# Sample values of a paged differential attention: weighing on GpSimd and summing over pages on VectorE, with one TensorE matmul against ones per slab

## The edit

The value slab x is multiplied in place by GpSimd with its eight columns of `pTs`, spread over 128 columns each (`weigh`), in the order `VW_AT` within GpSimd's program. VectorE then sums it over the pages into `vsum` in steps 2, 4, 6 and 8, two slabs each (`VSUM_AT`), and frees the ring's buffer. TensorE sums `vsum` over the tokens with one matmul against a column of ones, in steps 3, 5, 7 and 9. SyncE issues the query rows ("Q") before the value slabs 6 and 7, where it issued them after. The work on the sample output moves one step on.

```diff
--- before.py
+++ after.py
@@ -1011,6 +1011,7 @@
         donst = al.take(2, P)
         donb, junk = al.take(P), al.take(P)
         vs8 = al.take(P)
+        vsum = al.take(2, P)
         qb = al.take(NS, P)
         gqb, gkb = al.take(64), al.take(64)
         sgf = al.take(1)
@@ -1043,6 +1044,7 @@
         d_t2, d_t2e = sem("d_t2"), sem("d_t2e")
         d_kld, d_vld = sems("d_kld", 2), sems("d_vld", 2)
         d_ku, d_vu = sem("d_ku"), sem("d_vu")
+        d_vw = sem("d_vw")
 
         d_sb, d_st, d_snm, d_sex, d_spc = sem("d_sb"), sem("d_st"), sem("d_snm"), sem("d_sex"), sem("d_spc")
         d_ssq, d_sfo = sem("d_ssq"), sem("d_sfo")
@@ -1056,7 +1058,7 @@
         d_kst, d_vst, d_sst, d_rows = sem("d_kst"), sem("d_vst"), sem("d_sst"), sem("d_rows")
         CREDITS += [(x, 1) for x in (d_qs, d_t3, d_ns, d_nr, d_nn, d_ng, d_tr, d_te, d_kn, d_t2, d_t2e, d_sb, d_st, d_snm, d_sex, d_spc, d_ssq, d_sfo,
                                      d_sc, d_mx, d_nm, d_ex, d_pc, d_o, d_sq, d_rs, d_on, d_th)]
-        CREDITS += [(x, 2) for x in (d_ku, d_vu)]
+        CREDITS += [(x, 2) for x in (d_ku, d_vu)] + [(d_vw, 1)]
         CREDITS += [(x, 16) for x in (*d_gst, *d_ost, d_kst, d_vst, d_sst, d_rows)]
         Q0, K0, G0, V0 = 0, 3, 6, 9
         COLS = (0, 1, 3, 2)
@@ -1064,7 +1066,9 @@
         T1_AT = {1: [0], 2: [1], 3: [2], 4: [3], 5: [4], 6: [5], 10: [9], 11: [10, 11]}
         EARLY = 5
         NORM_AT = (4, 7)
-        V_AT = {0: [0], 1: [1], 2: [2], 3: [3], 4: [4], 5: [5], 6: [6], 7: [7]}
+        V_AT = {3: [0, 1], 5: [2, 3], 7: [4, 5], 9: [6, 7]}
+        VSUM_AT = {2: [0, 1], 4: [2, 3], 6: [4, 5], 8: [6, 7]}
+        VW_AT = ((0, 1, 2, 3), (4, 5), (6, 7))
         T2_AT = {8: 0, 9: 1}
 
         def diff_uses(proj, attn):
@@ -1079,7 +1083,7 @@
                     out += [("T1", x) for x in T1_AT.get(s, [])]
                 if attn and 2 <= s <= 9:
                     out.append(("D", s - 2))
-                if attn and s == 9:
+                if attn and s == 10:
                     out.append(("F",))
             return out + [("P",)] * proj
 
@@ -1139,7 +1143,7 @@
             def body(r, last_proj=False):
 
                 i = r.i
-                for what, x in (("V", 0), ("V", 1), ("K", 0), ("K", 1), ("W", 2), ("V", 2), ("W", 3), ("V", 3), ("V", 4), ("V", 5), ("V", 6), ("N", 0), ("V", 7), ("Q", 0), ("K", 2), ("K", 3), ("K", 4), ("K", 5), ("K", 6), ("N", 1), ("K", 7)):
+                for what, x in (("V", 0), ("V", 1), ("K", 0), ("K", 1), ("W", 2), ("V", 2), ("W", 3), ("V", 3), ("V", 4), ("V", 5), ("Q", 0), ("V", 6), ("N", 0), ("V", 7), ("K", 2), ("K", 3), ("K", 4), ("K", 5), ("K", 6), ("N", 1), ("K", 7)):
                     if what == "V" and r.attn:
                         slab(A["cache_v"], vring, d_vld, d_vu, r.p8, i - 1, x)
                     if what == "K" and r.proj:
@@ -1220,13 +1224,10 @@
                             pe.wait_ge(d_te, r.base.at(0) + 1)
                         scores(s)
                     for x in V_AT.get(s, []) if r.attn else []:
-                        pe.wait_ge(d_vld[x % 2], (r.p4.at(x // 2) * PAGES) * 16 + 16 * PAGES)
+                        pe.wait_ge(d_vu, r.p8.at(x) + 3)
                         bank_free("V", x)
-                        for p in range(PAGES):
-                            last = nc.tensor.matmul(DTR[:, 0:1], vring[:, x % 2, p * P:(p + 1) * P],
-                                                    pTs[:, p * NS + x:p * NS + x + 1], start=(p == 0),
-                                                    stop=(p == PAGES - 1))
-                        last.then_inc(d_tr, 1)
+                        nc.tensor.matmul(DTR[:, 0:1], vsum[:, x % 2, :], ones[:, 0:1], start=True, stop=True)\
+                          .then_inc(d_tr, 1)
                     if r.proj:
                         unit_chunk(pe, r.unit, s // NC_, s % NC_, FILL_AT[1], ks=range(0, KT // 2))
                     if r.attn and 1 <= s <= NBLK:
@@ -1266,7 +1267,7 @@
                         pe.wait_ge(d_on, done(r.p8.at(s - 2)))
                         bank_free("D", s - 2)
                         nc.tensor.transpose(DTR[:, 0:P], donb, ident[:, :]).then_inc(d_tr, 1)
-                    if r.attn and s == 9:
+                    if r.attn and s == 10:
                         pe.wait_ge(d_ssq, done(r.p1.at(0)))
                         bank_free("F")
                         nc.tensor.matmul(DTR[:, 0:NS], ones[:, :], osq2, start=True, stop=True).then_inc(d_tr, 1)
@@ -1337,7 +1338,6 @@
                         if x == 0:
                             act.wait_ge(d_sst, r.p1.at(0) * 16 + 16)
                         act.activation(osm[:, x:x + 1], DTR[:, 0:1], ACT.Copy).then_inc(d_te, 1)
-                        act.sem_inc(d_vu, 1)
                     if r.attn and 1 <= s <= NBLK:
                         tb = s - 1
                         for half in range(tb // 4 + 1):
@@ -1408,7 +1408,7 @@
                             last = act.activation(sef[0:NS, m:m + 1], sself[0:NS, m:m + 1], ACT.Exp,
                                                   bias=snm[0:NS, m:m + 1])
                         last.then_inc(d_sex, 1)
-                    if r.attn and s == 10:
+                    if r.attn and s == 11:
                         act.wait_ge(d_sfo, done(r.p1.at(0)))
                         act.dma_start(on_d[bass.ds(i - 1, 1), :, SEQ:T].rearrange("a p t -> (a p) t"), osm)\
                            .then_inc(d_sst, 16)
@@ -1506,7 +1506,7 @@
                         dve.wait_ge(d_mx, done(r.p16.at(2 * s + 1)))
                         nc.vector.tensor_scalar(nm2[:, s % 2, :], mx2[:, s % 2, :], -1.0, None, ALU.mult)\
                           .then_inc(d_nm, 1)
-                    if r.attn and s == 8:
+                    if r.attn and s == 9:
                         dve.wait_ge(d_te, done(r.tr("V", 7)))
                         ch.link(nc.vector.tensor_tensor(vsf, vsf, pTs[:, 64:72], ALU.mult))
                         ch.link(nc.vector.tensor_tensor(osm, osm, vsf, ALU.add))
@@ -1522,6 +1522,11 @@
                               .then_inc(unit_ev, 1)
                     if r.attn and EARLY <= s < NBLK:
                         combine(r, s)
+                    for x in VSUM_AT.get(s, []) if r.attn else []:
+                        dve.wait_ge(d_vw, done(r.p8.at(x)))
+                        dve.wait_ge(d_tr, done(r.tr("V", x - 2)) if x >= 2 else r.base.at(0) + 1)
+                        nc.vector.tensor_reduce(vsum[:, x % 2, :], vring[:, x % 2, :].rearrange("p (g d) -> p d g", d=P),
+                                                AX.X, ALU.add).then_inc(d_vu, 1)
                     if r.proj:
                         if s == 8:
                             dve.wait_ge(d_kn, done(r.n2.at(1)))
@@ -1583,11 +1588,22 @@
             out_dve(dve, ch, 1, UNIT_AT[1] + 32, [(4, 0)], LAST == 1, 0.5)
 
         def diff_pool(pool):
-            with pool.Fori(0, DH) as h:
-                unit, n2, n4 = Pos(UNIT_AT[1], h, 4), Pos(0, h, 2), Pos(0, h, 4)
+            def weigh(r, x):
+
+                pool.wait_ge(d_te, r.base.at(0) + 1)
+                pool.wait_ge(d_vld[x % 2], (r.p4.at(x // 2) * PAGES) * 16 + 16 * PAGES)
+                v3 = vring[:, x % 2, :].rearrange("p (g d) -> p g d", d=P)
+                pool.tensor_tensor(v3, v3, pTs[:, x:x + (PAGES - 1) * NS + 1:NS].rearrange("p (g a) -> p g a", a=1)
+                                   .to_broadcast([P, PAGES, P]), ALU.mult).then_inc(d_vw, 1)
+
+            def body(r):
+                unit, n2, n4 = r.unit, r.n2, r.n4
                 for j in range(4):
-                    split_lo(pool, unit, j + 1)
-                    if j in (0, 1):
+                    if r.proj:
+                        split_lo(pool, unit, j + 1)
+                    for x in VW_AT[j] if r.attn and j < 3 else ():
+                        weigh(r, x)
+                    if r.proj and j in (0, 1):
                         v, gain = ((qtk, gqb), (ktk, gkb))[j]
                         g3 = v.rearrange("p (g d) -> p g d", d=64)
                         pool.wait_ge(d_t3, done(n2.at(j)))
@@ -1602,6 +1618,8 @@
                             pool.wait_ge(d_ng, done(n4.at(2 * j + x)))
                             pool.tensor_tensor(part, part, gain.rearrange("p (a d) -> p a d", a=1)
                                                .to_broadcast([P, ge - ga_, 64]), ALU.mult).then_inc((d_qs, d_kn)[x], 1)
+
+            diff_rounds(pool, body)
             out_pool(pool, 1, UNIT_AT[1] + 32, [(4, 0)], LAST == 1)
 
 
```

## The computation

```python
def diff_attend_sample(q, k, v, cache_k, cache_v, layer, page_table, lam):
    ...
    def page_step(carry, xs):
        m, l, acc = carry
        pidx, pt = xs
        kp = cache_k[layer, pt].reshape(B, PAGE_SIZE, DIFF_HEADS, 2, DIFF_DK)
        vp = cache_v[layer, pt].astype(jnp.float32)
        ...
        s = jnp.einsum('bthmd,bshmd->bmhts', q, kp).astype(jnp.float32) * scale - slopes[:, None, None] * d[None]
        ...
        p = jnp.exp(s - m_new[..., None])
        l = l * corr + jnp.sum(p, axis=-1)
        acc = acc * corr[..., None] + jnp.einsum('bmhts,bshv->bmhtv', p, vp)
        return (m_new, l, acc), None
    ...
    o = acc / l[..., None]
    return jnp.moveaxis(o[:, 0] - lam * o[:, 1], 1, 2)
```

## Baseline

| | before |
|---|---|
| time, median of 3 (us) | 4203.27 (4198.47 to 4204.08) |
| profiled execution, its own time (us) | 4196.73 |
| its span (us) | 4194.8 |
| busy share PE / DVE / ACT / POOL | 84% / 42% / 29% / 21% |
| mean granted TensorE clock | 0.898 |
| DMA, mean | 93 GB/s |

### Profiler output for the unedited kernel

One profiled execution on the slowest core, in us unless ns is written; L12 is line 12 of the kernel. 1 busy time (PEld: TensorE's weight loads), 2 busy tenths in 40 slices (PEclk: granted clock), 3 DMA queues, 4 the chain that ended last, 5 costly groups with the idle time before them and its releaser, 6 DMA issues.

```text
span 4194.8 us, 64920 instructions
## 1 busy us (share of the span) xinstructions
PE 3533.3 (84%) x20553; PEld 3201.1 (76%) x20553; DVE 1759.2 (42%) x4536; ACT 1199.3 (29%) x2373; POOL 868.6 (21%) x572
## 2 busy tenths in 40 slices
PE   5999999988748768767767777998879999999889
PEld 4989888878746657666666667887779798989688
DVE  4232222243435565566556545666251413132421
ACT  3222222222213223223322323444132323222311
POOL 2111111133321111211111033222342011111231
PEclk8999999989978888878888678999889999999899
DMA  2233333361132322332332230222212424232621
GB/s 68 88 126 100 109 105 109 116 227 56 33 86 81 98 82 78 92 89 79 96 98 69 62 117 21 65 65 78 68 37 80 134 81 133 85 125 92 223 83 66
DMA packets 537102, 388.10 MB, mean 93 GB/s; under 512 B 36470, under 2 KB 488918, under 8 KB 536818
## 3 DMA queue, kind: packets, MB, share of 16 engines
q1 hardware_dynamic: 417206, 262.39, 21.1%
q10 hardware_dynamic: 119612, 122.28, 8.8%
HBM read 285.12 MB, written 99.43 MB: 92 GB/s over the span
## 4 chain that ended last, share of the span: by engine, by line
PE 60%; DVE 15%; issue 10%; ACT 5%; POOL 4%; SPq 4%; DMA 2%; ACTq 0%; DVEq 0%; POOLq 0%
PE psum L249 14%; PE psum L250 14%; PE psum L251 14%; SPq L1127 3%; PE psum L818 3%; PE psum L827 2%; POOL Hl L274 2%; PE psum L814 2%; PE psum L1226 2%; DVE hraw L350 2%; ACT Hh L271 1%; PE psum L810 1%; DVE arena L1537 1%; DVE arena L560 1%; DVE hraw L311 1%
## 5 line engine op out<-in xcount | busy, mean ns | idle before, releaser
L249 PE MATMUL psum<-Hh,Wh 128*128 128x384 f32 (+1 forms) x4896 | 1669.7, 341 | 220.9 <-POOL Hl L274 82.0
L250 PE MATMUL psum<-Hl,Wh 128*128 128x384 f32 (+1 forms) x4896 | 1616.6, 330 | 1.4 <-issue 1.4
L251 PE MATMUL psum<-Hh,Wl 128*128 128x384 f32 (+1 forms) x4896 | 1612.7, 329 | 0.0
L249 PEld LDWEIGHTS psum<-Hh,Wh 128*128 128x128 f32 x4896 | 966.6, 197 | 249.7 <-issue 121.3
L250 PEld LDWEIGHTS psum<-Hl,Wh 128*128 128x128 f32 x4896 | 969.3, 198 | 11.6 <-issue 10.6
L251 PEld LDWEIGHTS psum<-Hh,Wl 128*128 128x128 f32 x4896 | 964.9, 197 | 0.0
L225 POOL TENSOR_TENSOR Wl<-wraw,Wh 128x1024 fp32r<-128x1024 f32 (+1 forms) x208 | 496.7, 2388 | 2067.6 <-ACT Wh L221 2067.4
L221 ACT ACTIVATE Wh<-wraw 128x1024 fp32r<-128x1024 f32 (+1 forms) x208 | 215.6, 1037 | 320.9 <-PE psum L251 225.0
L274 POOL TENSOR_TENSOR Hl<-hraw,Hh 128x384 fp32r<-128x384 f32 (+1 forms) x252 | 226.2, 919 | 356.2 <-ACT Hh L271 356.2
L359 DVE TENSOR_TENSOR xT<-psum,xT 128x384 f32<-128x384 f32 x168 | 86.4, 514 | 369.5 <-PE psum L251 369.1
L1262 PE MATMUL psum<-arena 128*128 128x128 f32 x576 | 104.2, 344 | 125.3 <-ACT arena L1352 124.9
(11 more groups left out here) (216 smaller groups left out, 3890.3 us busy)
## 6 DMA issues: line engine op xcount, KB each, us to landing
wraw<-in_ret_w_in SPq DMA_DIRECT2D x96, 512.0 KB, 3.9
arena<-in_state_ret ACTq DMA_DIRECT2D x64, 512.0 KB, 6.1
out_ret_state_sample<-arena ACTq DMA_DIRECT2D x64, 512.0 KB, 2.8
arena<-in_cache_k SPq DMA_DIRECT2D x512, 64.0 KB, 1.9
arena<-in_cache_v SPq DMA_DIRECT2D x512, 64.0 KB, 1.9
arena<-scratch_v SPq DMA_DIRECT2D x64, 256.0 KB, 3.7
scratch_on<-arena ACTq DMA_DIRECT2D x64, 256.0 KB, 3.6
wraw<-in_ret_w_out SPq DMA_DIRECT2D x32, 512.0 KB, 3.8
```

Of the source, the lines that this page charges most:

```text
L249: nc.tensor.matmul(out, hi, xh, start=(k == 0), stop=False)
L250: nc.tensor.matmul(out, hi, xl, start=False, stop=False)
L251: last = nc.tensor.matmul(out, lo, xh, start=False, stop=(k == kt - 1))
```

## Timing with the edit

New time over old: 1.0529, so slower.

| | before | changed |
|---|---|---|
| time, median (us) | 4200.87 | 4422.34 (4419.64 to 4426.12) |
| ratio to before | | 1.0529 (1.0511 to 1.0547) |
| profiled execution, its span (us) | 4194.8 | 4417.9 |
| busy share PE / DVE / ACT / POOL | 84% / 42% / 29% / 21% | 79% / 45% / 27% / 22% |
| mean granted TensorE clock | 0.898 | 0.869 |

The account below looks back on a forecast made before the run. TensorE was taken to set the pace in steps 0 to 4, VectorE from step 4 on. Per round -3 - 4 + 3 + 12 + 4 = +12 us, 84 over 7 rounds, last round about 4 back: 4203 + 80 = 4283 us (4228 to 4340).

Parts of the forecast that it names:

- the queue's delay: SyncE's issue order in step 6: value slabs 6 and 7 go before key slabs 2 to 4; key slab 4 some 12 us late per round.
- strongest case for a gain: VectorE's slack in steps 6 and 7 absorbs the delay, TensorE's saving counts in six steps: about 4150 us; faster had 0.11.
- The products on GpSimd: 64 products of 1.9 us; small VectorE operations wait while GpSimd works: 3 us per round for slabs 4 and 5.
- a part of 4 us in step 8: VectorE waits in step 8 for the weighing of slabs 6 and 7, and sums them: 4 us more per round.
- The sum over pages: 64 added sums on VectorE, about 1.2 us each.
- 3 us a round from TensorE: Value-slab matmuls cut, 2.1 us per step; only first steps counted, until the queries' normalization: 3 us gained per round.
- 4 from the earlier query rows: Query rows issued earlier free VectorE of its wait for them (31.2 us in 7 rounds): 4 us gained per round.

## Afterwards

### Why the prediction was wrong: slower was right, and the loss was 2.8 times the size

Forecast were 4283 us (4228 to 4340); measured were 4422 us, a loss of 221 us against 80. The main cause of the loss is the order in which SyncE issues the slabs (a slab is one sample row's eight pages of keys or values). Its queue holds value slabs 6 and 7 ahead of key slab 2, the change lets their ring buffers be freed only by VectorE's sums in step 6 of a round's twelve, and VectorE then waits 18 us in each of seven rounds for key slab 2. With key slabs 2 to 4 issued first, and nothing else altered, the kernel took 4292 us: 126 of the 221 us came back.

- **The step that failed most: what the queue's delay is worth.** The prediction found this mechanism, and gave it 12 us a round: five slabs of 5.8 us and 2 us of landing, from the first sum of step 6 to key slab 4, less the 18.8 us that VectorE had needed from key slab 1 to 4 before. But key slab 2 is needed first, right behind key slab 1. Counted to it, the same numbers give three slabs and the landing, 19.4 us from the end of the first sum, against 4.3 us of work (the second sum and key slab 1): 15 us. Measured were 18.3, since SyncE needed 14.3 us, and not 11.6, for the two value slabs and the weights that it copies between them. And the time from key slab 2 to 4 is a chain of step 7 (scores, maximum, exponential, combination), which starts only when VectorE is through with key slab 2. It took 16.2 us in both kernels: it moved as a whole and hid nothing. The prediction's strongest case for a gain, that slack of VectorE in steps 6 and 7 takes the delay up, falls with it. With the slab issued in time, 18 us a round came back.
- **The products on GpSimd were counted in one place and act in several.** The prediction gave them 3 us a round for slabs 4 and 5, and a part of 4 us in step 8, where VectorE would wait for the product itself. That wait did not come (0.3 us over all 64 sums). With the products left out, 66 us were gone, 8 us in each of eight rounds on average. VectorE operations with two tensor inputs that start beside a product last until its end (1.58 and 1.83 us in place of 0.16 us), and in steps 5 and 8 those are links of the chain. The Trainium skill has this rule, in "SBUF — State Buffer", section "Who interferes with whom": a VectorE instruction with two SBUF inputs contends with a GpSimd instruction that reads SBUF, and the later one blocks. By that rule, the trace agrees: the operations that took 1.58 and 1.83 us have two such inputs. A one-input operation of one column took 0.15 us beside the same product, but one of two columns took 1.51 us in place of 0.17 beside another.
- **The sum over pages was mis-sized.** 1.2 us were taken from the key slabs' sum, which runs over neighbouring columns; the new one steps 128 columns from element to element and took 1.90 us. Beyond its part in the queue's delay, the prediction put only the sums of step 8 on the path. With the sum cut to one page, 69 us were gone, or 52 us when the other costs were out as well: 6 to 9 us a round.
- **The moved norm was left out.** The change moves the work on the sample output one step on, and the prediction gave that no price. In step 10 the norm's 2.9 us stand on the chain that ends the round, and in step 9 they fill a wait. Put back, with all else as changed, 30 us were gone.
- **The gains were about right in sum.** Forecast were 3 us a round from TensorE and 4 from the earlier query rows. With the key slabs issued first, the products left out, the norm put back and the sum cut to one page, the kernel was 39 us (30 to 47) faster than before, 5 us a round. No run tells the two gains apart: the wait for the query rows, 31.2 us before, is gone, and by itself it could be most of it. In the changed kernel the maximum of step 2 does start 4.7 us sooner in the round than before, but that of step 5 starts 1.7 us later.

Taken out of the changed kernel, order, products and norm together gave back 209 us and the sums 52 more, which ends 39 us below the kernel before. That 209 and 52 less 39 make the loss is so by construction and checks nothing; the sizes are what was measured. The direction of the forecast was no luck, since the mechanism that it rested on is the main cause.

What stays open: how much of the loss is the lower granted clock (0.73 against 0.82 in the rounds). It fell where TensorE had more idle time (282 us of 1072 before, 550 of 1311 in the changed kernel), and rose again as costs were taken out: to 0.75 with the key slabs first, 0.78 with order, products and norm altered, 0.79 with the sum cut as well. TensorE's matmuls other than those with the value slabs took 71 us more at the lower clock; how much of that lengthened the rounds is not shown, as no run held the waits and altered the clock.

### What to carry to other kernels

When a buffer's release moves to a later event, look at what stands *behind* the refill in the queue's fixed order, and price the first consumer that is held, not the last: here moving three loads forward in the queue was worth 126 us of a 221 us loss. A serial chain behind a late item moves as a whole, so slack between later items is no help unless the trace shows a wait there that would shrink. Work given to GpSimd is not free for VectorE: charge up to its length to the chain wherever VectorE runs small two-input operations beside it, and look in the trace for one-input ones that are held too.

### What the runs showed of the hardware

- A GpSimd product of 128x1024 (1.9 us) held up one-column VectorE operations with two tensor inputs until its end (1.58 and 1.83 us, not 0.16), and let a one-input operation of one column through in 0.15 us. One-input operations of two columns were held as well: 1.51 us beside a product, while none of the 64 took more than 0.17 us in the kernel before or without the products.
- A VectorE sum of 128x1024 f32 took 1.22 us over 64 neighbouring columns (16 results) and 1.90 us over eight elements 128 columns apart (128 results). The Trainium skill says in "SBUF — State Buffer", section "Door 1: The DMA port swizzle (why `[64,N]` ≈ `[32,N]`)", that accesses which cross to another 16-byte line pay a penalty; that would fit, but no run here altered the stride alone, and the number of results differs as well.
- The granted TensorE clock in the seven rounds fell from 0.82 to 0.73 of full speed while TensorE's busy time fell from 790 of 1072 us to 761 of 1311.
